# Chunked RWKV-7 scan on one Trainium2 core: the triangular inverse built from fresh products, with joined moving operands

## The chip, the cores and the metric

The kernel runs on one core of one Trainium2 chip. The metric is device time in microseconds (us) for one launch; the kernel before takes 6053.59 us (median of 3 runs, 6050.33 to 6060.71). TensorE is PE in the rows below (PEld is its weight load), VectorE is DVE, ScalarE is ACT, GpSimd is POOL and SyncE is SP.

## The reference, cut to what matters

The reference is one inference step of a two-layer backbone. Every layer has attention heads and an RWKV-7 time mixing side by side, then a PEER retrieval over 16384 experts. The change touches only the time mixing, a delta-rule recurrence that the reference runs token by token in both directions, 8 heads of 64 channels each:

```
def _rwkv_step(S, inp):
    r, w, kk, a, k, v = inp
    sk = jnp.einsum('bdhvk,bdhk->bdhv', S, kk)
    S = S * w[..., None, :] - sk[..., :, None] * (kk * a)[..., None, :] + v[..., :, None] * k[..., None, :]
    return S, jnp.einsum('bdhvk,bdhk->bdhv', S, r)
...
s_final, y = lax.scan(_rwkv_step, s0.astype(jnp.float32), xs)
y = y[:, :, 0] + jnp.flip(y[:, :, 1], axis=1)
```

## The kernel before, in words

A layer is a row of stages with a barrier between them: norm, input projection, attention, the scan (`rwkv_scan`, L941), output projection, experts. The two layers are one loop body run twice, so every scan instruction below runs in both layers.

The scan takes 640 tokens in 5 tiles of 128 tokens. A tile is two chunks of 64 tokens, in the two halves of the partitions; with 8 heads that is 16 blocks of 64 x 64. The two directions are two *streams*, whose instructions alternate on every engine; each has four PSUM banks. A tile runs like this:

- Head of the tile: five pair products (L1194) between aT, bT, kT and rT, which are the keys, rates and queries scaled with decays. 16 matmuls make one product. `quads` orders them over all four 64 x 64 quarters of PE. DVE masks the results out of PSUM (`masked`, L1080). aT, bT and kT are transposed on PE (L1217) and copied by ACT (`tokens`).
- Levels: a chunk needs the inverse of a 64 x 64 unit triangular matrix. It is kept as M and its transpose MT and doubled in five levels. A level makes X = PT M (PE, L1202, `chunk_product`), ACT copies X out of PSUM, PE makes MT X and X MT, and DVE subtracts these from M and MT (`update`). A chunk product is 16 matmuls on two quarters of PE. POOL masks LT for the next levels (`level_mask`).
- Tail: za and zq (MT times a_tok and q1), then A, R, b and y0 (L1211, `to_channels`, quads again), then two chunk steps of the state S and of the output (L1312, L1320).

The inputs of the next tile are made under the levels. ACT exponentiates the decays into W (`decays`, three instructions for each stream, called under levels 2 and 3); DVE multiplies them into aT, WC and bT (`ab`, after its updates of levels 3 and 4); POOL makes kT and rT (`rk`). Each engine runs its instructions in the order in which the code issues them, and an instruction whose semaphore is not up holds all that stand behind it on that engine. PE's instructions of the scan are fully unrolled over the five tiles.

Of the kernel before, what the change touches and what calls it, by code (L numbers as in the profile page):

```python
# [49 lines left out]
N_MASKS = 3 + LEVELS  # L50
# [844 lines left out]
def rwkv_stream(nc, s, w, d):  # L895
# [14 lines left out]

    home = w.home[d]
    W = home["W"].rearrange("p (n b t) -> p n b t", n=3, t=P)
    st.W_in, st.W_inv, st.W_ex = W[:, 0], W[:, 1], W[:, 2]
    st.aT, st.bT, st.kT, st.rT = (channels(home[n]) for n in ("aT", "bT", "kT", "rT"))
    st.LT, st.PT0, st.PT1, st.FT, st.GT = (blocks(home[n]) for n in ("LT", "PT0", "PT1", "FT", "GT"))
    st.M, st.MT, st.X, st.a_tok, st.q1 = (blocks(home[n]) for n in ("M", "MT", "X", "a_tok", "q1"))
    st.nb, st.kt = blocks(home["nb"]), blocks(home["kt"])
    st.za, st.zq = st.PT0, st.PT1
    st.rr = channels(home["X"])
    st.A = home["LT"].rearrange("p (c b k) -> p c b k", c=2, k=CHUNK)  # L920
    st.sum = home["a_tok"][:, 0:256]
# [5 lines left out]
    def mask(k):  # L927
        return w.masks[:, d, k, :]

    st.mask = lambda k: bcast(mask(k), 1, HEADS)  # L930
    st.mask4 = lambda k: bcast(bcast(mask(k), 1, RB), 1, 2)
# [9 lines left out]
def rwkv_scan(nc, s, w, layer):  # L941
# [3 lines left out]
    names = ["init_in", "w_ready", "ab_ready", "rk_ready", "prod_done", "prod_taken", "tr_done", "tr_taken", "q1_done",  # L945
             "q1_taken", "pt_ready", "x_done", "x_taken", "mx_done", "mtx_done", "m_ready", "mt_ready", "za_done",
             "zq_done", "za_taken", "zq_taken", "a_done", "a_taken", "r_done", "r_taken", "b_done", "y0_done",
             "y0_taken", "s_done", "ys_done", "st_ready", "ys_taken", "out_done", "chain"]
    streams = [rwkv_stream(nc, s, w, d) for d in range(2)]
    quads = ((0, 0), (1, 1), (0, 1), (1, 0))  # L950
    with stage(nc, *["r%d_%s" % (d, n) for d in range(2) for n in names]) as (block, *sems):
# [18 lines left out]

        @block.scalar
        def _(act):
# [10 lines left out]
            def tokens(st, i, n, dst, bank, sign):  # L983
                act.wait_ge(st.e["tr_done"], 3 * i + n)
                nc.scalar.activation(dst.rearrange("p (h b) k -> p h b k", h=2),
                                     st.ps[:, bank, :].rearrange("p (b h k) -> p h b k", h=2, k=CHUNK), ACT.Copy,
                                     scale=sign).then_inc(st.e["tr_taken"], 1)

            def take_q1(st, i):
                act.wait_ge(st.e["q1_done"], i + 1)  # L990
                nc.scalar.activation(st.q1, st.ps[:, 1, :].rearrange("p (j v) -> p j v", v=CHUNK),
                                     ACT.Copy).then_inc(st.e["q1_taken"], 1)

            def take_x(st, i, lv):
                act.wait_ge(st.e["x_done"], 5 * i + lv)
                nc.scalar.activation(st.X, st.ps[:, 0, :].rearrange("p (j v) -> p j v", v=CHUNK),
                                     ACT.Copy).then_inc(st.e["x_taken"], 1)

            def take_zq(st, i):
                act.wait_ge(st.e["zq_done"], i + 1)  # L1000
                nc.scalar.activation(st.zq, st.ps[:, 2, :].rearrange("p (j v) -> p j v", v=CHUNK),
                                     ACT.Copy).then_inc(st.e["zq_taken"], 1)

            def take_a(st, i):
                act.wait_ge(st.e["a_done"], i + 1)
                for c in range(2):
                    nc.scalar.activation(st.A[:, c].rearrange("p b k -> p (b k)"), st.ps[:, 3 * c, 0:256],
                                         ACT.Copy).then_inc(st.e["a_taken"], 1)
# [3 lines left out]
            for i in range(TILES):  # L1012
                for n, bank, sign in ((1, 0, 1.0), (2, 1, -1.0), (3, 0, 1.0)):
                    for st in streams:
                        tokens(st, i, n, (st.a_tok, st.nb, st.kt)[n - 1], bank, sign)
                for st in streams:
                    take_q1(st, i)
                for lv in range(1, LEVELS):
                    for st in streams:
                        take_x(st, i, lv)  # L1020
                    if lv in (2, 3) and i + 1 < TILES:
                        decays(streams[lv - 2], i + 1)
                for st in streams:
                    take_zq(st, i)
                for st in streams:
                    take_a(st, i)

        @block.gpsimd
        def _(pool):
            def level_mask(st, i, lv):  # L1030
                e = st.e
                if lv == 1:
                    pool.wait_ge(e["prod_taken"], 5 * i + 1)
                elif lv == 2:
                    pool.wait_ge(e["q1_done"], i + 1)
                else:
                    pool.wait_ge(e["x_done"], 5 * i + lv - 2)
                nc.gpsimd.tensor_tensor((st.PT0, st.PT1)[lv % 2], st.LT, st.mask(4 + lv),
                                        ALU.mult).then_inc(e["pt_ready"], 1)

# [14 lines left out]
            for i in range(TILES):  # L1055
                for lv in range(1, LEVELS):
                    for st in streams:
                        level_mask(st, i, lv)
                if i + 1 < TILES:
                    for n in range(2):  # L1060
                        for st in streams:
                            rk(st, i + 1, n)

        @block.vector
        def _(dve):
            v = nc.vector
            links = [Chain(dve, st.e["chain"]) for st in streams]
# [10 lines left out]
            def masked(st, i, done, dst, bank, half, k):  # L1078
                dve.wait_ge(st.e["prod_done"], 3 * i + done)
                v.tensor_tensor(dst.rearrange("p (h b) t -> p h b t", h=2),  # L1080
                                st.ps[:, bank:bank + 2, 256 * half:256 * half + 256].rearrange("p h (b t) -> p h b t", b=RB),
                                st.mask4(k), ALU.mult).then_inc(st.e["prod_taken"], 1)

            def update(st, i, lv):
                e = st.e
                if lv < LEVELS - 1:
                    dve.wait_ge(e["mx_done"], 4 * i + lv)
                    dve.wait_ge(e["m_ready"], 5 * i + lv)
                    v.tensor_tensor(st.M, st.M, st.ps[:, 2, :].rearrange("p (j t) -> p j t", t=CHUNK),
                                    ALU.subtract).then_inc(e["m_ready"], 1)  # L1090
                dve.wait_ge(e["mtx_done"], 5 * i + lv)
                dve.wait_ge(e["mt_ready"], 6 * i + lv)
                v.tensor_tensor(st.MT, st.MT, st.ps[:, 3, :].rearrange("p (j t) -> p j t", t=CHUNK),
                                ALU.subtract).then_inc(e["mt_ready"], 1)

            def y_of(st, i):
                return s.x[:, 4:8, token(st, i)].rearrange("p b (c t) -> p c b t", c=2)

            v.memset(streams[0].state[0], 0.0).then_inc(streams[0].e["chain"], 1)
            links[0].n += 1  # L1100
            for st in streams:
                ab(st, 0)
            for i in range(TILES):
                for st in streams:
                    masked(st, i, 1, st.LT, 0, 0, 0)
                for st in streams:
                    masked(st, i, 1, st.PT0, 0, 1, 0)
                for st in streams:
                    masked(st, i, 2, st.M, 2, 0, 3)
                for st in streams:  # L1110
                    masked(st, i, 2, st.FT, 2, 1, 1)
                for st in streams:
                    dve.wait_ge(st.e["prod_taken"], 5 * i + 3)
                    v.tensor_tensor(st.M, st.M, st.ident, ALU.add).then_inc(st.e["m_ready"], 1)
                marks = []
                for st, link in zip(streams, links):
                    marks.append(link.mark(v.tensor_tensor(st.MT, st.LT, st.mask(4), ALU.mult)))
                for st, at in zip(streams, marks):
                    dve.wait_ge(st.e["chain"], at)
                    v.tensor_tensor(st.MT, st.MT, st.ident, ALU.add).then_inc(st.e["mt_ready"], 1)  # L1120
                for st in streams:
                    masked(st, i, 3, st.GT, 2, 0, 2)
                for lv in range(1, LEVELS):
                    for st in streams:
                        update(st, i, lv)
                    if lv == 3 and i + 1 < TILES:
                        ab(streams[0], i + 1)
                    if lv == 4 and i + 1 < TILES:
                        ab(streams[1], i + 1)
                for st in streams:  # L1130
                    dve.wait_ge(st.e["za_done"], i + 1)
                    v.tensor_copy(st.za, st.ps[:, 1, :].rearrange("p (j t) -> p j t", t=CHUNK)).then_inc(st.e["za_taken"], 1)
# [1408 lines left out]
```

## Time and profile before

| what | value |
|---|---|
| runs | 6053.59 us median, 6050.33 to 6060.71 |
| the profiled execution | 6041.68 us, span 6039.9 us, mean granted clock 0.961 |
| PE busy | 5538.2 us (92%), 53444 instructions |
| DVE busy | 3316.2 us (55%) |
| ACT busy | 2205.1 us (37%) |
| POOL busy | 2219.7 us (37%) |

The span is nearly all PE. Most of it is the experts stage. The scan takes the stretch from 523 to 811 us of the span in the first layer and from 3479 to 3766 us in the second. PE matmul ends are modelled, so two matmuls that follow each other overlap in the rows; the distance between the starts is what a product takes from PE. A matmul in fp32 shows as two records, and the counts (x32) are of records.

### The profile page before, as it was taken

How to read it: one execution, taken by the hardware profiler on the slowest of the kernel's cores; microseconds unless marked ns; L12 is line 12 of the kernel's file. 1: busy time of each engine (PE TensorE's matmuls, PEld its weight loads, DVE VectorE, ACT ScalarE, POOL GpSimd, SP SyncE). 2: the span in 40 equal slices, each digit the busy share in tenths (PEclk: the TensorE clock that was granted, in tenths of full speed). 3: DMA queues.
4: the chain of work that ended last, by engine and by line, in shares of the span. 5: the costliest groups of instructions: out<-in, count | busy, mean ns of one | idle time of the engine just before them, and what ended most of it. 6: DMA issues, size and time to landing. Idle time of an engine off the chain costs nothing. (4 is left out here: it accounts for less than half of the span.)

```text
span 6039.9 us, 130192 instructions
## 1 busy us (share of the span) xinstructions
PE 5538.2 (92%) x53444; PEld 5352.4 (89%) x53444; DVE 3316.2 (55%) x6178; ACT 2205.1 (37%) x2717; POOL 2219.7 (37%) x1048
## 2 busy tenths in 40 slices
PE   5877897899999999999979688799999999999999
PEld 2757887899999999999968488699999999999999
DVE  4545547756565146566645465496555541656655
ACT  4433222355555622222224332224555564222221
POOL 0002222365566543343300032225556564334332
PEclk8988998999999999999989799899999999999999
DMA  5200012245555565445411000224555556554553
GB/s 200 81 34 13 5 59 84 96 164 177 175 176 182 165 220 174 163 165 175 142 71 51 19 7 17 84 69 135 177 174 180 176 168 226 167 170 163 170 167 111
DMA packets 304063, 778.41 MB, mean 129 GB/s; under 512 B 23724, under 2 KB 109228, under 8 KB 299496
## 3 DMA queue, kind: packets, MB, share of 16 engines
q1 hardware_dynamic: 303592, 771.81, 37.9%
q8 instruction: 335, 5.49, 0.4%
q14 instruction: 136, 1.11, 0.1%
HBM read 586.38 MB, written 185.34 MB: 128 GB/s over the span
## 5 line engine op out<-in xcount | busy, mean ns | idle before, releaser
L2135 POOL TENSOR_TENSOR ex_v_lo<-ex_v_raw,ex_v_hi 128x1024 fp32r<-128x1024 f32 x256 | 692.1, 2724 | 1071.4 <-ACT ex_v_hi L2041 1071.4
L335 PE MATMUL ex_ps<-tk_h_hi,tk_u_hi 128*128 128x320 f32 x4096 | 966.4, 317 | 44.0 <-POOL tk_u_lo L2123 34.8
L2123 POOL TENSOR_TENSOR tk_u_lo<-tk_u_raw,tk_u_hi 128x1024 fp32r<-128x1024 f32 x256 | 655.5, 2561 | 883.2 <-ACT tk_u_hi L2011 870.5
L335 PE MATMUL ex_ps<-ex_wa_hi,ex_v_hi 128*128 128x320 f32 x4096 | 935.1, 310 | 18.8 <-issue 18.8
L335 PE MATMUL ex_ps<-tk_h_hi,tk_u_lo 128*128 128x320 f32 x4096 | 938.3, 310 | 3.8 <-issue 3.8
L335 PE MATMUL ex_ps<-tk_h_lo,tk_u_hi 128*128 128x320 f32 x4096 | 937.0, 310 | 0.0
L335 PE MATMUL ex_ps<-ex_wa_hi,ex_v_lo 128*128 128x320 f32 x4096 | 934.8, 309 | 0.0
L335 PE MATMUL ex_ps<-ex_wa_lo,ex_v_hi 128*128 128x320 f32 x4096 | 934.7, 309 | 0.0
L2295 DVE TENSOR_TENSOR ex_y<-ex_y,ex_ps 128x640 f32<-128x640 f32 x496 | 405.9, 818 | 671.4 <-PE ex_ps L335 666.7
L335 PEld LDWEIGHTS ex_ps<-tk_h_hi,tk_u_hi 128*128 128x128 f32 x4096 | 680.0, 190 | 46.1 <-POOL tk_u_lo L2123 35.7
L335 PEld LDWEIGHTS ex_ps<-ex_wa_hi,ex_v_hi 128*128 128x128 f32 x4096 | 686.5, 188 | 19.3 <-issue 19.3
L335 PEld LDWEIGHTS ex_ps<-tk_h_hi,tk_u_lo 128*128 128x128 f32 x4096 | 688.0, 189 | 4.8 <-issue 4.8
L335 PEld LDWEIGHTS ex_ps<-tk_h_lo,tk_u_hi 128*128 128x128 f32 x4096 | 689.5, 189 | 0.0
L335 PEld LDWEIGHTS ex_ps<-ex_wa_lo,ex_v_hi 128*128 128x128 f32 x4096 | 686.2, 188 | 0.0
L335 PEld LDWEIGHTS ex_ps<-ex_wa_hi,ex_v_lo 128*128 128x128 f32 x4096 | 686.1, 188 | 0.0
L2254 DVE CUSTOM_DVE_ANT_0 ex_ps<-x,tk_silu 128x512 f32<-128x512 f32 x384 | 346.2, 901 | 611.9 <-DMA x<-in_w_mod_rows 599.8
L2130 POOL TENSOR_TENSOR x<-tk_one_hot,tk_g_hk 128x512 f32<-128x512 bf16 x320 | 556.6, 1745 | 82.0 <-PE ex_ps L1944 77.8
L2035 ACT ACTIVATE tk_grid<-ex_ps 128x512 f32<-128x512 f32 x320 | 356.3, 1113 | 474.3 <-PE ex_ps L1944 474.3
L2041 ACT ACTIVATE ex_v_hi<-ex_v_raw 128x1024 fp32r<-128x1024 f32 x256 | 268.3, 1048 | 693.9 <-PE ex_ps L335 693.9
L2046 ACT ACTIVATE ex_wa_hi<-x 128x640 fp32r<-128x640 f32 x256 | 189.4, 740 | 619.9 <-DVE x L2280 619.9
L2028 ACT ACTIVATE x<-tk_one_hot 128x512 f32<-128x512 bf16 x320 | 391.3, 1223 | 17.0 <-issue 9.1
L2286 DVE TENSOR_TENSOR ex_wa_lo<-x,ex_wa_hi 128x640 fp32r<-128x640 f32 x256 | 374.1, 1461 | 30.4 <-ACT ex_wa_hi L2046 21.3
(341 smaller groups left out, 8333.9 us busy)
## 6 DMA issues: line engine op xcount, KB each, us to landing
tk_u_raw<-in_expert_u SPq DMA_DIRECT2D x256, 512.0 KB, 4.2
ex_v_raw<-in_expert_v SPq DMA_DIRECT2D x256, 512.0 KB, 3.6
act_spill<-tk_act_e SPq DMA_DIRECT2D x256, 320.0 KB, 2.3
grid_scratch<-tk_grid SPq DMA_DIRECT2D x160, 512.0 KB, 5.4
ex_g<-grid_scratch SPq DMA_DIRECT2D x64, 1280.0 KB, 11.0
x<-in_w_mod_rows SPq DMA_DIRECT2D x192, 256.0 KB, 4.6
ex_a<-act_spill SPq DMA_DIRECT2D x32, 1280.0 KB, 7.8
x<-act_spill SPq DMA_DIRECT2D x32, 1280.0 KB, 8.0
```

What stands on the lines that cost most here:

```text
L335: ins = nc.tensor.matmul(out[:, q, 0:HALF], a, b[:, q * HALF:(q + 1) * HALF], start=(first and n == 0), stop=(last and n == 2))
L2028: nc.scalar.activation(on_j[:, n % S], tokens_of(n // B % 2, 1, n % B), ACT.Copy).then_inc(e["onj"], 1)
L2035: nc.scalar.activation(grid[:, half, :, at * B:(at + 1) * B].rearrange("p i t -> p t i"), ps_g[:, n % S], ACT.Copy).then_inc(e["taken"], 1)
L2041: nc.scalar.activation(v_hi[h][:, k], v_raw[:, k], ACT.Copy).then_inc(e["v_hi"], 1)
L2046: nc.scalar.activation(wa_hi[h][:, k], wa[:, k % 2], ACT.Copy).then_inc(e["wa_hi"], 1)
L2123: nc.gpsimd.tensor_tensor(u_lo[:, at % 2], u_raw[:, at % 3], u_hi[:, at % 2].bitcast(F32), ALU.subtract).then_inc(e["u_split"], 1)
L2130: nc.gpsimd.tensor_tensor(on_i[:, n % S], tokens_of(n // B % 2, 0, n % B), bcast(g_hk[:, at], 2, P), ALU.mult).then_inc(e["oni"], 1)
L2135: nc.gpsimd.tensor_tensor(v_lo[h][:, k], v_raw[:, k], v_hi[h][:, k].bitcast(F32), ALU.subtract).then_inc(e["v_split"], 1)
L2254: last = v.tensor_tensor_reduce(ps_m, w_mod[:, n % 2], silu[:, k, n % 2 * 512:n % 2 * 512 + 512], 1.0, 0.0, ALU.mult, ALU.add, tile_sums[: ...
L2286: v.tensor_tensor(wa_lo[h][:, k], wa[:, k % 2], wa_hi[h][:, k].bitcast(F32), ALU.subtract).then_inc(e["wa_split"], 1)
L2295: v.tensor_tensor(yb, yb, new, ALU.add).then_inc(e["y_added"], 1)
```

## The change

The inverse is no longer updated in place. A level makes Q = UT X (X and UT hold the identity and the current corner), DVE multiplies Q with a mask out of PSUM, and that is the next X (`corner`); PE also makes X UT, and ACT copies it out as the next UT (`turned`). Both products of both streams are made as "Q of stream 0, Q of stream 1, transpose of stream 0, transpose of stream 1". There are six Q and five transposes. POOL adds the identity to UT once for each tile instead of masking ten times. The three transposes to tokens stand behind levels 0, 1 and 2.

Operands that share their stationary side now lie side by side, so that one matmul moves 128 columns: a with (b, k), b with (a, r), M with (nf), a_tok with wf, PT with wf. q1, za and zq go, and with them the second terms of b and y0. b, y0 and the two state steps accumulate in the same PSUM banks, so DVE's extra additions go too.

```diff
 ACT
-                for lv in range(1, LEVELS):
-                    for st in streams:
-                        take_x(st, i, lv)
-                    if lv in (2, 3) and i + 1 < TILES:
-                        decays(streams[lv - 2], i + 1)
+                for lv in range(1, LEVELS):
+                    for st in streams:
+                        turned(st, i, lv)
+                    if lv <= 3:
+                        for st in streams:
+                            tokens(st, i, lv, (st.a_tok, st.nf[:, :, 0, :], st.kg[:, :, 0, :])[lv - 1], (1.0, -1.0, 1.0)[lv - 1])
+                    elif i + 1 < TILES:
+                        decays(streams[lv - 4], i + 1)
 DVE
+            def corner(st, i, lv):
+                dve.wait_ge(st.e["q_done"], LEVELS * i + lv)
+                cut(st.X[lv % 2], one_bank(st, 0), st.mask4(5 + lv), st.e["x_ready"])
...
+                for st in streams:
+                    e = st.e
+                    dve.wait_ge(e["ap_done"], i + 1)
+                    cut(st.X0, by_head(st, 0, 0), st.mask4(5), e["x_cut"])
+                    dve.wait_ge(e["lf_done"], i + 1)
+                    cut(st.UT, by_head(st, 2, 0), st.mask4(0), e["ut_cut"])
+                    dve.wait_ge(e["x_cut"], i + 1)
+                    v.tensor_tensor(st.X0, st.X0, st.ident, ALU.add).then_inc(e["x_ready"], 1)
+                for st in streams:
+                    cut(st.PT, by_head(st, 0, 1), st.mask4(3), st.e["p_taken"])
+                    cut(st.nf[:, :, 1, :], by_head(st, 2, 1), st.mask4(1), st.e["f_taken"])
+                for st in streams:
+                    dve.wait_ge(st.e["kr_done"], i + 1)
+                    cut(st.kg[:, :, 1, :], by_head(st, 2, 0), st.mask4(2), st.e["kr_taken"])
                 for lv in range(1, LEVELS):
                     for st in streams:
-                        update(st, i, lv)
-                    if lv == 3 and i + 1 < TILES:
-                        ab(streams[0], i + 1)
-                    if lv == 4 and i + 1 < TILES:
-                        ab(streams[1], i + 1)
+                        corner(st, i, lv)
+                    if lv in (3, 4) and i + 1 < TILES:
+                        ab(streams[lv - 3], i + 1)
...
+                for st in streams:
+                    dve.wait_ge(st.e["pw_done"], i + 1)
+                    dve.wait_ge(st.e["kr_taken"], i + 1)
+                    v.tensor_tensor(twin_pairs(st.kg), twin_pairs(st.kg), whole(st), ALU.subtract).then_inc(st.e["kg_ready"], 1)
 PE
+                    pair_products(st, 0, st.aT, st.bk).then_inc(e["ap_done"], 1)
...
+                    pair_products(st, 2, st.bT, st.ar).then_inc(e["lf_done"], 1)
                 for st in streams:
+                    pe.wait_ge(st.e["f_taken"], i + 1)
+                    pe.wait_ge(st.e["ut_cut"], i + 1)
+                    pair_product(st, 2, st.kT, st.rT).then_inc(st.e["kr_done"], 1)
+                for lv in range(LEVELS):
                     for st in streams:
                         e = st.e
+                        pe.wait_ge(e["x_ready"], LEVELS * i + lv + 1)
+                        pe.wait_ge(e["ut_ready"], LEVELS * i + lv + 1)
+                        if lv == 0:
+                            pe.wait_ge(e["p_taken"], i + 1)
+                        chunk_product(st, 0, st.UT, st.X[lv % 2]).then_inc(e["q_done"], 1)
+                    if lv < LEVELS - 1:
+                        for st in streams:
+                            chunk_product(st, 1, st.X[lv % 2], st.UT).then_inc(st.e["qt_done"], 1)
...
+                    twin_product(st, st.M, st.nf).then_inc(st.e["wf_done"], 1)
...
+                            last = mm(st.ps[rows(h), 2 + c, P * b:P * b + P], st.a_tok[rows(c), j, :],
+                                      st.wf[rows(c), j].rearrange("p n t -> p (n t)"), start=True, stop=True)
+                    last.then_inc(e["ar_done"], 1)
+                    twin_product(st, st.PT, st.wf).then_inc(e["pw_done"], 1)
```

The change moves instructions on all engines. Three places follow as they stand in program order.

On DVE, levels 3 to 5 of the first tile, before (M0 and MT0 are the inverse and its transpose of stream 0, W0 the decays, aT0, WC0 and bT0 the inputs of the next tile; a 1 is stream 1):

```order
L1089 TENSOR_TENSOR rw_M0<-rw_M0,rw_ps 128x512
L1093 TENSOR_TENSOR rw_MT0<-rw_MT0,rw_ps 128x512
L1089 TENSOR_TENSOR rw_M1<-rw_M1,rw_ps 128x512
L1093 TENSOR_TENSOR rw_MT1<-rw_MT1,rw_ps 128x512
L1072 TENSOR_TENSOR rw_aT0<-rw_W0,mix 128x512
L1075 COPY rw_WC0<-rw_W0 128x8
L1076 TENSOR_TENSOR rw_bT0<-rw_W0,z 128x512
L1089 TENSOR_TENSOR rw_M0<-rw_M0,rw_ps 128x512
```

The same place on DVE now (X00 and X10 are the two buffers of X of stream 0, X01 and X11 those of stream 1; ar and bk hold aT and bT):

```order
L1063 TENSOR_TENSOR rw_X10<-rw_ps,rw_masks 128x512
L1063 TENSOR_TENSOR rw_X11<-rw_ps,rw_masks 128x512
L1056 TENSOR_TENSOR rw_ar0<-rw_W0,mix 128x512
L1059 COPY rw_WC0<-rw_W0 128x8
L1060 TENSOR_TENSOR rw_bk0<-rw_W0,z 128x512
L1063 TENSOR_TENSOR rw_X00<-rw_ps,rw_masks 128x512
L1063 TENSOR_TENSOR rw_X01<-rw_ps,rw_masks 128x512
L1056 TENSOR_TENSOR rw_ar1<-rw_W1,mix 128x512
L1059 COPY rw_WC1<-rw_W1 128x8
L1060 TENSOR_TENSOR rw_bk1<-rw_W1,z 128x512
L1063 TENSOR_TENSOR rw_X10<-rw_ps,rw_masks 128x512
L1063 TENSOR_TENSOR rw_X11<-rw_ps,rw_masks 128x512
```

`ab` kept its place: it stands after level 3 (stream 0) and level 4 (stream 1), ahead of the next level's work.

On ACT, the copies of the levels and the decays W0 and W1 of the next tile, before (X0 and X1 are the copies of X, one pair for each level from 1 to 5):

```order
L996 ACTIVATE rw_X0<-rw_ps 128x512
L996 ACTIVATE rw_X1<-rw_ps 128x512
L996 ACTIVATE rw_X0<-rw_ps 128x512
L996 ACTIVATE rw_X1<-rw_ps 128x512
L980 ACTIVATE rw_W0<-cum 128x512 x3
L996 ACTIVATE rw_X0<-rw_ps 128x512
L996 ACTIVATE rw_X1<-rw_ps 128x512
L980 ACTIVATE rw_W1<-cum 128x512 x3
```

On ACT now, from the third pair of copies on (UT0 and UT1 are the transposed products; the rows begin with the third pair, which is followed by the last transpose to tokens):

```order
L1003 ACTIVATE rw_UT0<-rw_ps 128x512
L1003 ACTIVATE rw_UT1<-rw_ps 128x512
L993 ACTIVATE rw_kg0<-rw_ps 128x8x64
L993 ACTIVATE rw_kg1<-rw_ps 128x8x64
L1003 ACTIVATE rw_UT0<-rw_ps 128x512
L1003 ACTIVATE rw_UT1<-rw_ps 128x512
L988 ACTIVATE rw_W0<-cum 128x512 x3
L1003 ACTIVATE rw_UT0<-rw_ps 128x512
L1003 ACTIVATE rw_UT1<-rw_ps 128x512
L988 ACTIVATE rw_W1<-cum 128x512 x3
```

The decays moved from behind the second and third pair of copies to behind the fourth and fifth.

On PE, the head of a tile and level 0 now (ar and bk are the joined operands; 64x2x64 is a moving operand of 128 columns; moving operand last):

```order
L1177 MATMUL rw_ps<-rw_bk0,rw_ar0 64x2x64 x16
L1177 MATMUL rw_ps<-rw_bk1,rw_ar1 64x2x64 x16
L1177 MATMUL rw_ps<-rw_ar0,rw_bk0 64x2x64 x16
L1177 MATMUL rw_ps<-rw_ar1,rw_bk1 64x2x64 x16
L1169 MATMUL rw_ps<-rw_ar0,rw_bk0 64x64 x16
L1169 MATMUL rw_ps<-rw_ar1,rw_bk1 64x64 x16
L1188 MATMUL rw_ps<-rw_X00,rw_UT0 64x64 x16
L1188 MATMUL rw_ps<-rw_X01,rw_UT1 64x64 x16
L1188 MATMUL rw_ps<-rw_UT0,rw_X00 64x64 x16
L1188 MATMUL rw_ps<-rw_UT1,rw_X01 64x64 x16
L1200 MATMUL rw_ps<-ident,rw_ar0 128x128 x4
L1200 MATMUL rw_ps<-ident,rw_ar1 128x128 x4
```

Before, eight transposes of each stream's aT and bT stood between the first pair products and the product of kT and rT (L1169 now); they have moved behind it, into the levels. In the whole body the scan has 3480 matmuls on PE now and 4920 before.

## Rows read from the trace of the kernel before

**Rows 1.** Waits of PE in the first layer's scan: line, releaser, total us, times, longest.
```profile
PE rw_ps L1211 <- issue: 14.5, 13, 1.9
...
PE rw_ps L1194 <- issue: 7.7, 7, 2.0
```

**Rows 2.** Timeline of PE (start, length, idle before): first product of tiles, second layer.
```profile
3479.12 1.13 PE L1194 MATMUL rw_ps<-rw_aT,rw_bT 64*64 64x64 f32 x32 [1.44 <-DVE rw_bT L1076]
...
3535.86 0.53 PE L1194 MATMUL rw_ps<-rw_aT,rw_bT 64*64 64x64 f32 x21
...
3708.49 0.69 PE L1194 MATMUL rw_ps<-rw_aT,rw_bT 64*64 64x64 f32 x32
```

**Rows 3.** Timeline of PE: issue waits in one tile of the first layer.
```profile
688.68 0.27 PE L1211 MATMUL rw_ps<-rw_PT,rk 64*64 64x64 f32 x1 [1.65 <-issue]
...
692.15 0.27 PE L1211 MATMUL rw_ps<-rw_FT,rw_PT 64*64 64x64 f32 x1 [1.38 <-issue]
```

**Rows 4.** Timeline: the end of a tile's head, level 1 and the start of level 2.
```profile
592.05 1.16 PE L1194 MATMUL rw_ps<-rw_rT,rw_kT 64*64 64x64 f32 x64
593.14 1.09 PE L1217 MATMUL rw_ps<-ident,rw_kT 128*128 128x128 f32 x8
...
596.09 2.03 PE L1202 MATMUL rw_ps<-rw_M,rw_PT 64*64 64x64 f32 x64
597.95 1.10 PE L1202 MATMUL rw_ps<-rw_X,rw_MT 64*64 64x64 f32 x32
598.89 1.10 PE L1202 MATMUL rw_ps<-rw_MT,rw_X 64*64 64x64 f32 x32
599.10 0.69 DVE L1089 TENSOR_TENSOR rw_M<-rw_M,rw_ps 128x512 f32<-128x512 f32 x1 [2.12 <-PE rw_ps L1202]
```

**Rows 5.** Timeline of PE: 128 moving columns on half the array, attention stage.
```profile
511.35 0.64 PEld L818 LDWEIGHTS at_ps_o<-at_pt,at_vs 128*64 128x64 f32 x12 [0.17 <-issue]
...
511.95 0.25 PEld L818 LDWEIGHTS at_ps_o<-at_pt,at_cv 128*64 128x64 f32 x4
```

**Rows 6.** Timeline: DVE masks two streams in the head of a tile.
```profile
590.90 1.28 DVE L1080 TENSOR_TENSOR rw_FT<-rw_ps,rw_masks 128x512 f32<-128x512 f32 x2
```

**Rows 7.** Timeline: decays on ACT under level 2, `ab` on DVE after level 3.
```profile
603.77 0.60 ACT L996 ACTIVATE rw_X<-rw_ps 128x512 f32<-128x512 f32 x1 [0.34 <-PE rw_ps L1202]
604.26 1.67 ACT L980 ACTIVATE rw_W<-cum 128x512 f32<-128x512 f32 x3
...
613.71 0.69 DVE L1072 TENSOR_TENSOR rw_aT<-rw_W,mix 128x512 f32<-128x512 f32 x1
```

**Rows 8.** Timeline: decays, `rk`, `ab` and the first product at the scan's start.
```profile
519.93 3.25 ACT L980 ACTIVATE rw_W<-cum 128x512 f32<-128x512 f32 x6 [7.83 <-PEq L73]
...
521.17 1.27 POOL L1050 TENSOR_TENSOR rw_kT<-rw_W,mix 128x512 f32<-128x512 f32 x1 [133.58 <-ACT rw_W L980]
521.65 0.81 DVE L1075 COPY rw_WC<-rw_W 128x8 f32<-128x8 f32 x1 [0.36 <-ACT rw_W L980]
...
523.11 1.14 PE L1194 MATMUL rw_ps<-rw_aT,rw_bT 64*64 64x64 f32 x32 [9.79 <-DVE rw_bT L1076]
```

**Rows 9.** Groups of DVE: the addition of 128 x 640 out of PSUM.
```profile
L2295 DVE TENSOR_TENSOR ex_y<-ex_y,ex_ps 128x640 f32<-128x640 f32 x496 | 405.9, 818 | 671.4 <-PE ex_ps L335 666.7
```

**Rows 10.** PE by stretch: us, busy (instructions), granted clock, DMA share, GB/s.
```profile
571.10:573.00 1.90, 0.01 (x2) 1.00 0.00 0
573.40:576.70 3.30, 3.04 (x116) 0.50 0.02 5
811.20:814.50 3.30, 0.03 (x1) 1.00 0.12 40
815.70:819.00 3.30, 3.30 (x8) 0.50 0.94 329
3765.70:3768.90 3.20, 0.00 (x0) 0.89 0.12 41
3768.30:3775.00 6.70, 6.07 (x12) 0.50 0.76 262
```

More of the change, by code:

```diff
@@ new lines, in advance @@
+                def advance(st, n):
+                    e, c = st.e, st.order[n]
+                    now = first_state(st, i) if n == 0 else st.state[1]
+                    dve.wait_ge(e["s_done"], 2 * i + n + 1)
+                    if now is st.init:
+                        dve.wait_ge(e["init_in"], 16)
+                    elif i or n:
+                        dve.wait_ge(e["st_ready"], 2 * i + n)
+                    else:
+                        dve.wait_ge(e["cleared"], 1)
+                    if st.d == 0 and i == 1 and n == 1:
+                        dve.wait_ge(e["out_done"], 16)
+                    v.tensor_tensor(st.state[1 - n], st.ps[:, c, 0:256], now, ALU.add).then_inc(e["s_taken"], 1)
@@ new lines, in decay @@
+                def decay(st, n):
+                    dve.wait_ge(st.e["s_taken"], 2 * i + n + 1)
+                    new = st.state[1 - n].rearrange("p (b v) -> p b v", b=RB)
+                    if st.d == 1 and i == TILES - 2 and n == 1:
+                        v.memset(new, 0.0).then_inc(st.e["st_ready"], 1)
+                    else:
+                        v.tensor_tensor(new, new, bcast(st.WC[:, i % 2, st.order[n]], 2, CHUNK),
+                                        ALU.mult).then_inc(st.e["st_ready"], 1)
@@ L1183, in _ @@
+                for st in streams:
+                    decay(st, 1)
         @block.tensor
@@ L1188, in rows, with pair_product @@
                 return slice(CHUNK * n, CHUNK * n + CHUNK)
[L1190 removed]
+            def pair_product(st, bank, left, right):
                 for b in range(RB):
                     for h, c in quads:
[L1194 to L1196 removed]
+                        last = mm(by_head(st, bank, 0)[rows(c), h, b, :], left[rows(h), b, rows(c)],
+                                  right[rows(h), b, rows(c)], start=(b == 0), stop=(b == RB - 1))
+                return last
@@ new lines, in pair_products, with chunks @@
+            def pair_products(st, bank, left, right):
+                for b in range(RB):
+                    for h, c in quads:
+                        last = mm(st.ps[rows(c), bank + h, :].rearrange("p (n b t) -> p n b t", n=2, b=RB)[:, :, b, :],
+                                  left[rows(h), b, rows(c)], right[rows(h), :, b, rows(c)], start=(b == 0),
+                                  stop=(b == RB - 1))
+                return last
+            def chunks():
+                return [(j, c) for j in range(HEADS) for c in range(2)]
@@ L1198, in chunk_product @@
             def chunk_product(st, bank, left, right):
-                for j in range(HEADS):
-                    for c in range(2):
-                        last = mm(st.ps[rows(c), bank, rows(j)], left[rows(c), j, :], right[rows(c), j, :], start=True,
-                                  stop=True)
-                return last
-            def to_channels(st, banks, terms):
-                for b in range(RB):
-                    for n, (left, right) in enumerate(terms):
-                        for h, c in quads:
-                            last = mm(st.ps[rows(h), banks[c], rows(b)], left(c, h * RB + b), right(c, h * RB + b),
-                                      start=(n == 0), stop=(n == len(terms) - 1))
-                return last
@@ L1215, in to_tokens @@
-            def to_tokens(st, bank, src):
-                for b in range(RB):
-                    last = tr(st.ps[:, bank, b * P:(b + 1) * P], src[:, b, :], s.ident[:])
-                last.then_inc(st.e["tr_done"], 1)
-            def head(ap):
-                return lambda c, j: ap[rows(c), j, :]
-            def value(st, i):
-                tok = s.v_tok[:, st.tile[i], :]
-                return lambda c, j: tok[rows(c), (j % RB) * P + (j // RB) * CHUNK:(j % RB) * P + (j // RB) * CHUNK + CHUNK]
+                for j, c in chunks():
+                    last = mm(st.ps[rows(c), bank, rows(j)], left[rows(c), j, :], right[rows(c), j, :], start=True, stop=True)
@@ new lines, in chunk_product, with twin_product, to_tokens @@
+                return last
+            def twin_product(st, left, right):
+                for j, c in chunks():
+                    last = mm(st.ps[rows(c), j // RB, P * (j % RB):P * (j % RB) + P], left[rows(c), j, :],
+                              right[rows(c), j].rearrange("p n t -> p (n t)"), start=True, stop=True)
+                return last
+            def to_tokens(st, src):
+                for b in range(RB):
+                    last = tr(st.ps[:, 3, b * P:(b + 1) * P], src[:, b, :], s.ident[:])
+                last.then_inc(st.e["tr_done"], 1)
@@ L1227, in _, with value @@
+            def value(st, i, c, j):
+                return s.v_tok[rows(c), st.tile[i], (j % RB) * P + (j // RB) * CHUNK:(j % RB) * P + (j // RB) * CHUNK + CHUNK]
             for i in range(TILES):
```

317 lines of the change are left out of this document (111 added, 206 removed).

## The prediction

> **What bounds the kernel now.** The page's busy table comes first: PE is busy 92% of the span, so the question inside the scan is what PE does and what it waits for. The list of waits of PE, taken over one layer's scan, is to be read for who released PE: it is nearly all "issue", 14.5 us at L1211 and 7.7 us at L1194 [rows 1], which no other engine explains. The timeline of PE gives the period of a tile: its first product starts at 3479.12 in the second layer, tile 2 at 3535.86, tile 5 at 3708.49 [rows 2], so a middle tile takes (3708.49 - 3535.86) / 3 = 57.5 us, and ten tiles make about a tenth of the span.
>
> Inside a level PE is never idle: products on two quarters follow each other at 597.95, 598.89 and, from the pair that starts at 596.09, 0.93 us each [rows 4]. I call this c = 0.93. Pair products on four quarters cost 593.14 - 592.05 = 1.09 us for two, so q = 0.54 each [rows 4]. The "issue" waits stand only where quad products follow each other: 1.65 and 1.38 us, 3.47 us apart [rows 3]. Between them lie 128 matmul records, with their weight loads 256 instructions. In the levels the same 256 instructions need 128 / 32 x 0.93 = 3.7 us, a little more than 3.47, and there is no such wait. I read them as PE's code arriving no faster than that. They fall on the tail of one tile and the head of the next, four such places in a layer: 22.2 / 4 = 5.6 us each.
>
> **What goes, for one tile (both streams).** Chunk products before: q1 2, five levels 28, za and zq 4, together 34. Now: six Q and five transposes for two streams 22, and four products of 128 columns (wf, pw). The trace has no 64-row product of 128 columns. Its bounds are one narrow product and two. The nearest row moves 128 columns over half the array: 12 records in 0.60 us, 50 ns each [rows 5], against 0.93 / 32 = 29 ns here. That is nearer to two, and I take two: 8 units, in all 30. Saved: 4 x 0.93 = 3.7 us. Quads: the five first products stay equal under the same rule (two wide and one narrow for each stream); A, R, b and y0 had 12, now ar counts 4 and b and y0 4. Saved: 4 x 0.54 = 2.2 us. Transposes and state steps stay. PE work: -5.9 us; were wide products as cheap as narrow ones, 7.0 us more (4c and 6q).
>
> Issue waits: a wide product takes twice as long for the same instructions, and long runs of narrow quads are gone. I take all 5.6 us away; bounds 0 and 5.6.
>
> **What comes: the head.** Transposes no longer fill PE here. Counted from the tile's first product, PE ends the four wide products at 4 x 2q = 4.3. DVE can cut UT of stream 0 at 3.5 (its product, the third, ends at 3.2; a result reaches DVE 0.2 to 0.3 after the next product's start, 599.10 against 598.89 [rows 4]). Then seven DVE instructions of 0.64 (two took 1.28, the first of a row 0.69 [rows 6]) end at 8.0 with the cut of nf of stream 0; they hold X + I, the stream-1 cuts and both PT. Only then may kT rT of stream 0 start, and that of stream 1 after two more, 1.28 later. PE stands idle 8.0 - 4.3 = 3.7 us and, after a product of 0.54, 0.8 more: +4.5. Behind the product of stream 1 stands Q of level 0, so nothing fills it. The bound below is 3.0, if DVE's state work of the tile before is done earlier. POOL's addition to UT (1.3 us) ends before that and is hidden.
>
> **What comes: two waits in the levels.** This is the largest term. Before, the decays of the next tile left ACT under level 2 (604.26) and `ab` on DVE used them at 613.71 without a wait [rows 7]. Now ACT has them behind its fourth pair of copies of UT, which PE makes in its level 3 (PE counts levels from 0), while DVE still has `ab` of stream 0 right behind the corners of level 3 and ahead of those of level 4. So: PE ends X UT of level 3; ACT copies it (0.27 + 0.5); then come three exponentials; DVE stands in `ab` until they are there; behind `ab` waits the corner of level 4, whose product has long been done; and PE's next instruction is Q of level 4, which needs that corner. Nothing else stands in PE's queue that could go first. The chain has a pattern in the trace: at the scan's start ACT begins at 519.93, POOL begins kT at 521.17, DVE's small copy waits beside it (0.81 us) and PE starts at 523.11, 3.18 us after ACT began [rows 8]. With the copy ahead and the corner (0.65) behind: 0.76 + 3.13 + 0.65 = 4.55 us of idle PE, where it had none. Did the small copy cost nothing, it would be 3.7. The same happens with stream 1 between levels 4 and 5: 9.1 us for a tile (7.4 to 9.1). The last tile of a layer has no next one and no such wait. That a level now has one evacuation on its path and not two earns nothing, since PE never waited in a level.
>
> **What comes: the tail.** The subtraction from kg has 1024 elements; by 818 ns for 640 [rows 9] and 0.69 for 512 it takes 1.2 us. PE ends pw of stream 1, makes b of stream 0 and waits for the second subtraction (0.27 + 1.2 - 0.54 = 0.9), then briefly for rr: +1.4.
>
> Sum for a tile: -5.9 - 5.6 + 4.5 + 9.1 + 1.4 = +3.5; the last of a layer, without the 9.1, -5.6. Eight and two: 28.0 - 11.2 = +17 us, with the clock as it was.
>
> **The clock.** Inside the first layer's scan PE never waited longer than 2.0 us for issue [rows 1], and with one of these waits the granted clock went from 1.00 (2.4 GHz) to the low level: after 1.9 us of waiting (571.1 to 573.0) PE ran at 0.50, 1.2 GHz, from 573.4 to 576.7 [rows 10]. After the scan's end PE idles 3.3 and 3.2 us, and then runs at half clock for 3.3 and 6.7 us, though busy [rows 10]. The new stretches of 4.55 and 3.7 us are longer than each of these. I expect a half-clock stretch after nearly every one. Half a clock costs half the stretch: 1.6 to 3.3 us. Part of it falls into the idle time itself, so I take 2.0 for a level wait and 1.4 for the head (where kT rT waits anyway): 16 x 2.0 + 10 x 1.4 = 46 us. The Trainium skill says the same (TensorE: Matmul & The Clock Gate, "Why this matters for your kernels"): idle gaps between bursts of matmuls put the clock back to the low level, so that gaps are to be avoided. The trace agrees with it at the three places above, and this rule speaks against the change.
>
> Total: 17 + 46 = +63 us on the profiled execution of 6041.7 (span 6039.9 and 1.8 around it, neither touched otherwise), 6105 us. The median of the runs is 12 us above that execution, so I forecast 6053.6 + 63 = 6117 us.
>
> **Rivals.**
> - *The clock holds.* The waits are as above, but PE keeps 2.4 GHz: 6053.6 + 17 = 6071 us (6056 to 6085). For it: two issue waits of about 2 us left the clock alone. Against: both waits over 3 us in [rows 10] did not.
> - *Joined operands are cheap.* If a product costs by its matmuls and not by its columns, 7.0 us go from each tile, of which the head hides 1.5 behind DVE: 55 to 70 us in all, 6047 to 6062 us, no change. It decides once a wide product on two quarters takes less than 1.3 us. Against: 50 ns for 128 columns [rows 5]. The Trainium skill has a rule of this kind (TensorEngine Tiling, "Instruction Overhead"): each matmul carries some 60 cycles however few columns it moves; joining 160 matmuls of a tile would save an estimated 4 us by it. The trace disagrees for this form: 64 records in 1.09 us [rows 4] are 17 ns each, less than those cycles alone.
> - *Faster: the level waits are not there.* One mechanism decides it: ACT's exponentials end before DVE comes to `ab`, because ACT passes its fourth pair of copies early enough. Then 16 x (4.55 + 2.0) = 105 us fall away and the levels give back what the smaller count saves: 6117 - 105 = 6012 us. It would need the exponentials to start 4 us earlier than PE's level 3 ends; the order on ACT forbids that, and only a misreading of it would allow it.
> - *The change doesn't do what it says*: PE's matmuls of the scan fall from 4920 to 3480 in the code, so this rival is out.
>
> **How the numbers follow.** Forecast (waits and clock) 0.60, with its own range 6085 to 6150; clock holds 0.17; joined operands cheap 0.12; no level waits 0.11. Runs of this kernel lie within 0.2% (12 us) of each other, and that is what a measurement tells from no change. Below 6041: the last rival and the lower end of the cheap one, 0.14. Between 6041 and 6066: part of the second and third, 0.13. Above: 0.73. The range 6040 to 6150 leaves out the last rival and a little at both ends. Unknown sizes inside it: wide products (0 to -7.0 us a tile), issue waits (0 to -5.6), the clock (0 to 3.3 us for each new wait).
>
> **What would show it.** Right: `ab`'s first multiplication on DVE waits for ACT's exponentials in eight tiles, about 4.5 us of idle PE ahead of Q of levels 4 and 5 with DVE as releaser, half clock behind them, last tiles near 50 us, other tiles over 62, almost no "issue" in the list of waits of PE, wide products at 1.8 us. Wrong: middle tiles under 57 us, or DVE without a wait at `ab`; or a granted clock near 1.00 through the scan, which would bring the first rival.

## The result, and the profile after

The changed kernel takes 6094.12 us (median; 6087.11 to 6096.59), the kernel before 6052.61 in the same comparison: a ratio of 1.0064, 95% interval 1.0047 to 1.0082. It is 41.5 us slower; the forecast was +63. The profiled execution took 6092.47 us, its span 6090.7 at a mean granted clock of 0.950 (before 6041.68, 6039.9 and 0.961). PE is busy for 5523.3 us in 47684 instructions, 14.9 us less and 5760 fewer than before.

PE's waits in the first layer's scan come first, to be held against [rows 1] (line, releaser, total us, times, longest):

```profile
PE rw_ps L1188 <- DVE rw_X L1063: 34.4, 8, 4.3
PE rw_ps L1169 <- DVE rk L1063: 19.3, 10, 3.5
PE rw_ps L1177 <- DVE rw_bk L1060: 11.5, 2, 10.1
PE rw_ps L1262 <- DVE rw_kg L1111: 4.3, 5, 0.9
```

"issue" is gone from the list, and DVE has taken its place: eight waits of 4.3 us ahead of Q (the levels), ten in the head (two a tile, the longer one 3.5), five in the tail. The third row is the scan's start, 11.2 before. ("issue" stands for a wait that nothing in the profile ends.) Who releases the eight stands in the timeline of a middle tile:

```profile
616.33 0.60 ACT L1003 ACTIVATE rw_UT<-rw_ps 128x512 f32<-128x512 f32 x1 [2.31 <-PE rw_ps L1188]
...
627.07 0.60 ACT L1003 ACTIVATE rw_UT<-rw_ps 128x512 f32<-128x512 f32 x1 [0.34 <-PE rw_ps L1188]
627.57 1.67 ACT L988 ACTIVATE rw_W<-cum 128x512 f32<-128x512 f32 x3
628.22 0.69 DVE L1056 TENSOR_TENSOR rw_ar<-rw_W,mix 128x512 f32<-128x512 f32 x1 [7.23 <-ACT rw_W L988]
628.79 1.26 POOL L1035 TENSOR_TENSOR rw_bk<-rw_W,mix 128x512 f32<-128x512 f32 x1 [23.75 <-ACT rw_W L988]
629.27 0.81 DVE L1059 COPY rw_WC<-rw_W 128x8 f32<-128x8 f32 x1 [0.35 <-ACT rw_W L988]
630.00 0.68 DVE L1060 TENSOR_TENSOR rw_bk<-rw_W,z 128x512 f32<-128x512 f32 x1
630.60 1.28 DVE L1063 TENSOR_TENSOR rw_X<-rw_ps,rw_masks 128x512 f32<-128x512 f32 x2
631.33 3.68 PE L1188 MATMUL rw_ps<-rw_X,rw_UT 64*64 64x64 f32 x64 [4.31 <-DVE rw_X L1063]
```

DVE stands 7.23 us in `ab` (L1056) for the exponentials, which ACT could make only behind the copy of 627.07; the corner at 630.60 comes behind `ab`, and Q at 631.33 behind the corner. In [rows 7] the same exponentials began at 604.26 and `ab` at 613.71 with no wait. At 616.33 ACT had been idle for 2.31 us, room enough for 1.67 us of exponentials.

The clock, by stretches (us, PE busy (instructions), granted clock, DMA share, GB/s): one ahead of the wait, the wait, the two that follow it, and the two scans whole.

```profile
612.30:626.00 13.70, 13.70 (x382) 1.00 0.02 4
627.00:631.30 4.30, 0.03 (x2) 0.92 0.01 2
631.30:634.80 3.50, 3.47 (x64) 0.50 0.02 5
634.80:638.00 3.20, 3.20 (x68) 0.59 0.00 0
...
529.90:840.10 310.20, 250.61 (x6840) 0.88 0.01 3
3509.10:3820.10 311.00, 251.52 (x6840) 0.88 0.01 3
```

PE ran at 1.00 before the wait; behind it the 64 records of the Q pair, at 0.50 (1.2 GHz), take 3.47 us instead of the 1.86 of [rows 4]. Over windows of 1 us, (1 - granted clock) x 2 adds up to 147.4 us at the low level in the two scans; before it was 21.9. From their first product to their last the scans take 310.1 and 311.0 us, before 288.1 and 289.9 (the second one from 3475.7): +43.1 of the 50.8 us between the spans; the medians lie 41.5 apart.

### The profile page after: what moved, and what is told of

The parts are those of the page before. It is cut to its first block and busy times, and to the rows that moved or that the text cites. A ratio compares the mean times of both kernels' runs of the same rounds, so it can differ in the third digit from the quotient of the medians.

```text
span 6090.7 us, 118166 instructions
## 1 busy us (share of the span) xinstructions
PE 5523.3 (91%) x47684; PEld 5332.0 (88%) x47684; DVE 3271.1 (54%) x6040; ACT 2192.6 (36%) x2677; POOL 2127.6 (35%) x968
## 5 line engine op out<-in xcount | busy, mean ns | idle before, releaser
L2101 POOL TENSOR_TENSOR tk_u_lo<-tk_u_raw,tk_u_hi 128x1024 fp32r<-128x1024 f32 x256 | 640.3, 2502 | 881.2 <-ACT tk_u_hi L1989 872.5
L335 PEld LDWEIGHTS ex_ps<-ex_wa_hi,ex_v_hi 128*128 128x128 f32 x4096 | 686.1, 188 | 19.3 <-issue 19.3
L2108 POOL TENSOR_TENSOR x<-tk_one_hot,tk_g_hk 128x512 f32<-128x512 bf16 x320 | 571.5, 1792 | 77.0 <-PE ex_ps L1922 72.3
```

The lines of the kernel that those rows point to most:

```text
L335: ins = nc.tensor.matmul(out[:, q, 0:HALF], a, b[:, q * HALF:(q + 1) * HALF], start=(first and n == 0), stop=(last and n == 2))
L2101: nc.gpsimd.tensor_tensor(u_lo[:, at % 2], u_raw[:, at % 3], u_hi[:, at % 2].bitcast(F32), ALU.subtract).then_inc(e["u_split"], 1)
L2108: nc.gpsimd.tensor_tensor(on_i[:, n % S], tokens_of(n // B % 2, 0, n % B), bcast(g_hk[:, at], 2, P), ALU.mult).then_inc(e["oni"], 1)
```

## The experiments

Theory: the next tile's exponentials come late on ACT, DVE's `ab` holds up the corners behind it, PE idles and then runs at half clock; these waits and the head's eat more than the smaller count of products saves. Rivals: the half clock has another cause than the idling; the wide products cost the time; the waits only move.

**Decays early.** On ACT alone:

```diff
-                    elif i + 1 < TILES:
-                        decays(streams[lv - 4], i + 1)
+                    if lv in (2, 3) and i + 1 < TILES:
+                        decays(streams[lv - 2], i + 1)
```

> The changed kernel with ACT's three decays for the next tile issued behind the 2nd and 3rd pair of turned copies, as the kernel before had them behind its 2nd and 3rd pair, instead of behind the 4th and 5th. Theory (the two level waits per tile and the half clock behind them are the loss): DVE's ab finds its factors ready, the corners of levels 4 and 5 come in time, and the 16 waits of 4.31 us (69 us) go; of the half clock 3.5 to 7 us of every stretch behind such a wait lie at 1.2 GHz in the trace, worth 1.7 to 3.5 us each, 27 to 56 us. So 5970 to 6000 us, faster than both kernels. Rival 1 (the head wait and its clock are the loss, the level waits only move): another wait of about 4 us takes their place, within 20 us of 6094. Rival 2 (the extra products of the new algebra are the loss): 6025, the waits gone but the clock no better.

Measured: 5987.87 us, ratio to before 0.9888 (0.9873 to 0.9903), 106 us less than the change as made. PE's waits in the first scan:

```profile
PE rw_ps L1169 <- DVE rk L1063: 18.1, 8, 3.5
PE rw_ps L1177 <- DVE rw_bk L1060: 11.5, 2, 10.1
PE rw_ps L1262 <- DVE rw_kg L1111: 4.3, 5, 0.9
PE rw_ps L1177 <- issue: 0.4, 1, 0.4
```

The level waits are gone and nothing of their size came for them; the middle tiles go from 62 to 65 us to 51. Two moved calls turn a loss into a gain.

**Decays late, `ab` later.** ACT as in the change; DVE makes `ab` of stream 0 behind level 5, of stream 1 behind the wf copies:

```diff
-                    if lv in (3, 4) and i + 1 < TILES:
-                        ab(streams[lv - 3], i + 1)
+                    if lv == 5 and i + 1 < TILES:
+                        ab(streams[0], i + 1)
...
                     v.tensor_copy(st.wf[:, RB:HEADS].rearrange("p b n t -> p (b n t)"), st.ps[:, 1, :]).then_inc(st.e["w_high"], 1)
+                if i + 1 < TILES:
+                    ab(streams[1], i + 1)
```

> The changed kernel with ACT's decays left where they are, late, and DVE's ab moved back instead: of stream 0 behind the corners of level 5, of stream 1 behind the wf copies. Theory (ACT's lateness hurts only because the corners stand behind ab in DVE's order): the level waits go as in the run with the early decays, and with them the half clock behind them, 5980 to 6005 us (the kg subtractions may come up to 0.9 us later per tile, 8 us). Rival (ACT itself is what everything waits for, through POOL's k and r of the next tile): the wait moves to the head of the next tile, about 4 us in 8 tiles with its clock, 6025 to 6060 us.

Measured: 5987.72 us, 0.9897 (0.9882 to 0.9912). The same time from the other end of the coupling, and the same list of waits (18.1, 11.6 and 4.3 us). ACT's lateness alone costs nothing; what cost was an instruction that waits for ACT standing ahead of one that PE waits for.

**Filler in the waits.** Four products into a bank that is free, ahead of Q of levels 4 and 5; nothing reads them:

```diff
                 for lv in range(LEVELS):
+                    if lv >= 4 and i + 1 < TILES:
+                        for st in streams:
+                            pe.wait_ge(st.e["tr_taken"], 3 * i + 3)
+                            chunk_product(st, 3, st.PT, st.a_tok)
+                            chunk_product(st, 3, st.PT, st.a_tok)
```

> The changed kernel with four chunk products into the free bank 3 put on PE ahead of Q of levels 4 and 5 (nothing reads what they write): 64 extra products of a stream pair, 3.7 us at the full clock, inside each level wait of 4.31 us. The wait stays, PE is just not idle in it. If the half clock behind the waits comes from PE's idling: the wait shown shrinks to 0.6 us, the Q pair behind it takes 1.9 instead of 3.5 us, and the kernel gains 1.7 to 3.5 us per wait, 27 to 56 us: 6038 to 6067 us. If the half clock has another cause than the idling (rival), the stretches stay, and the fillers at 1.2 GHz take longer than the wait that covers them: 6094 to 6150 us.

Measured: 6057.82 us, 1.0003 (0.9994 to 1.0012). PE in a middle tile, then the stretch of the Q pair (columns as above):

```profile
618.62 3.90 PE L1188 MATMUL rw_ps<-rw_a_tok,z 64*64 64x64 f32 x128
623.11 2.08 PE L1188 MATMUL rw_ps<-rw_X,rw_UT 64*64 64x64 f32 x64 [0.58 <-DVE rw_X L1063]
625.02 2.03 PE L1188 MATMUL rw_ps<-rw_UT,rw_X 64*64 64x64 f32 x64
```

```profile
623.10:625.00 1.90, 1.89 (x64) 1.00 0.04 9
```

The chain on ACT and DVE is as late as before (3.9 + 0.58 us), but the Q pair behind it runs at 1.00 and takes 1.91 us again (625.02 - 623.11). Useless work in the gap saves 36.3 us, and it removes 82.0 us at the low level (147.4 to 65.4): 0.44 us for each. (The two scans alone are 32.4 us shorter, 0.40 us for each.) The run with the early decays, with 64.9 us at the low level, lost as many, so its 106 us part into 69 of waits and some 36 of clock. The rival on the clock falls.

**Wide products split.** Every product of 128 moving columns made as two of 64 (the same for the head's, and for A and R):

```diff
-                    last = mm(st.ps[rows(c), j // RB, P * (j % RB):P * (j % RB) + P], left[rows(c), j, :],
-                              right[rows(c), j].rearrange("p n t -> p (n t)"), start=True, stop=True)
+                    for n in range(2):
+                        at = P * (j % RB) + CHUNK * n
+                        last = mm(st.ps[rows(c), j // RB, at:at + CHUNK], left[rows(c), j, :], right[rows(c), j, n, :],
+                                  start=True, stop=True)
```

> The changed kernel with every product of 128 moving columns issued as two of 64 (head, wf, A and r, PT by wf). Theory (a wide product costs two narrow ones, and the issue waits of the kernel before came from the number of PE instructions): no change in busy time, 192 more matmuls per tile, and issue waits of PE where the halves run faster than their code arrives: 0 to 3 us per tile, 6094 to 6125 us. Rival (joined operands are cheap): the head's and the tail's products take longer by their cheap half, 0.4 us or more for each pair, 4 us per tile: 6130 us or more, with the wide products' time visibly less than twice that of the narrow ones.

Measured: 6134.00 us, 1.0130 (1.0115 to 1.0146): the rival's number. The trace gives it to the other side. The split adds 160 matmuls a tile (3200 records in all), not 192. Its waits in the first scan:

```profile
PE rw_ps L1189 <- DVE rw_X L1063: 34.4, 8, 4.3
PE rw_ps L1169 <- DVE rk L1063: 16.5, 7, 3.5
...
PE rw_ps L1178 <- issue: 9.0, 7, 2.1
PE rw_ps L1267 <- DVE rw_kg L1111: 2.8, 4, 0.8
PE rw_ps L1293 <- issue: 1.6, 2, 0.9
PE rw_ps L1302 <- issue: 1.4, 2, 0.9
```

Issue is back, 28.6 us in both scans with the smaller rows, and 27.3 us more at the low level, 12 us by the 0.44 above: 40.6 us. The run is 39.9 slower and waits 8.3 less in head and tail, which leaves 7.6 us, 0.8 a tile, for the products themselves. A and R and then PT by wf of stream 0 at full clock, first split, then (the changed kernel) joined:

```profile
582.07 1.15 PE L1258 MATMUL rw_ps<-rw_wf,rw_a_tok 64*64 64x64 f32 x61
...
584.87 1.55 PE L1258 MATMUL rw_ps<-rw_wf,rw_a_tok 64*64 64x64 f32 x61
```

```profile
585.51 1.08 PE L1253 MATMUL rw_ps<-rw_wf,rw_a_tok 64*64 64x128 f32 x30
586.43 1.80 PE L1194 MATMUL rw_ps<-rw_wf,z 64*64 64x128 f32 x30
...
588.13 1.08 PE L1253 MATMUL rw_ps<-rw_wf,rw_a_tok 64*64 64x128 f32 x30
```

2.80 us against 2.62: joining saves 0.18 us on these two of a tile's ten wide products; five such pairs would be 0.9, near the 0.8. The other side had the issue waits right (2.9 us a tile, 0 to 3 expected) and left out the clock. Not all of those 27.3 us are owed to the new waits. Half, 13.6 us, lie behind the level waits of the third tile in both layers, which are no longer than before. One of them (4.30 us in both kernels), first in the changed kernel, where it ends at 695.98, then in the split one, where it ends at 699.86:

```profile
695.50:698.80 3.30, 2.82 (x52) 0.50 0.02 5
699.00:705.60 6.60, 2.29 (x79) 1.00 0.00 0
```

```profile
698.70:705.40 6.70, 5.54 (x104) 0.50 0.01 2
```

With the same wait, the low stretch is twice as long. The other half lies at the head of four tiles, where an issue wait of 1.6 to 2.1 us now stands ahead of the head's own wait. Why a stretch is the short or the long one stays open.

**The old kernel with the late decays.** One piece of the change in the kernel before:

```diff
-                    if lv in (2, 3) and i + 1 < TILES:
-                        decays(streams[lv - 2], i + 1)
+                    if lv in (4, 5) and i + 1 < TILES:
+                        decays(streams[lv - 4], i + 1)
```

> The kernel before, with one thing of the change alone: ACT's decays of the next tile behind its 4th and 5th pair of evacuations instead of the 2nd and 3rd. Theory: the same chain (exponentials, ab, then the update that PE waits for) takes 3.8 us from the exponentials' start here too, but at level 4 PE has four chunk products of 0.93 us to make meanwhile and waits some 0.6 us, and at level 5 two, and waits about 2.4 us: 3 us in 8 tiles, 24 us, and up to 16 for the clock behind the longer one: 6075 to 6100 us. Rival (the lateness costs only in the new algebra, the old levels hide it): within 10 us of 6054. Second rival (each wait costs as much as in the changed kernel): 6054 + 69 + 37 = 6160 us.

Measured: 6079.68 us, 1.0051 (1.0038 to 1.0065), +27. PE's waits in the first scan that [rows 1] has not:

```profile
PE rw_ps L1202 <- DVE rw_MT L1093: 9.1, 4, 2.4
...
PE rw_ps L1202 <- DVE rw_M L1089: 2.6, 4, 0.7
```

2.4 and 0.7 us, as worked out from the products that PE still has. The order on ACT costs in either algebra; the new one has fewer products to lay over it, and pays 34.4 / 4 = 8.6 us a tile instead of (9.1 + 2.6) / 4 = 2.9.

**The head reordered**, on top of the early decays. DVE: X0 and PT of both streams, then UT and X0 + I, then nf. PE: straight to level 0, the kr product behind level 3 (DVE cuts it behind the corners of level 5):

```diff
 PE
-                for st in streams:
-                    pe.wait_ge(st.e["f_taken"], i + 1)
-                    pe.wait_ge(st.e["ut_cut"], i + 1)
-                    pair_product(st, 2, st.kT, st.rT).then_inc(st.e["kr_done"], 1)
...
+                        if lv == 3:
+                            pe.wait_ge(st.e["tr_taken"], 3 * i + 3)
+                            pair_product(st, 2, st.kT, st.rT).then_inc(st.e["kr_done"], 1)
```

> As the run with the early decays, and the head in another order: DVE cuts X0 and PT as soon as the first pair of products is done, then UT, and adds the identity to X0, and cuts nf last; PE goes from the head's products straight to level 0 (the kr product, which waits for the nf cut, moves to level 3 and its cut behind the corners of level 5). Theory: PE then waits only for UT's cut and POOL's addition of the identity (about 0.3 + 0.8 us instead of 3.54 + 0.50), so 3 us per tile less, and the 4 us at half clock behind the head (2 us) become fewer: 30 to 50 us below the run with the early decays, 5925 to 5965 us. Rival: DVE's chain is as long in any order and the wait shows at level 0 or at the first corners instead: within 10 us of the run with the early decays.

Measured: 5973.32 us, 0.9868 (0.9852 to 0.9883): 14.6 us less than with the early decays alone, half of the least expected. The head of a tile, on all engines:

```profile
583.21 0.68 DVE L1063 TENSOR_TENSOR rw_UT<-rw_ps,rw_masks 128x512 f32<-128x512 f32 x1
...
583.97 3.33 POOL L1043 TENSOR_TENSOR rw_UT<-rw_UT,rw_ident 128x512 f32<-128x512 f32 x2 [7.82 <-DVE rw_UT L1063]
...
585.71 1.15 PE L1190 MATMUL rw_ps<-rw_X,rw_UT 64*64 64x64 f32 x32 [2.80 <-issue]
587.39 1.97 PE L1190 MATMUL rw_ps<-rw_X,rw_UT 64*64 64x64 f32 x32 [0.53 <-issue]
```

The wait became one for POOL: UT of stream 0 is cut only at 583.21, behind X0 and PT of both streams, POOL's two additions take 1.67 us each, and PE starts as the first ends (583.97 + 1.67 = 585.64). The profile calls that "issue"; POOL's row beside it tells it from the waits of [rows 3], which end with no such row.

**The head, one stream after the other**, on top of the run before. DVE makes all four instructions of stream 0 first, PE makes both products of level 0 for stream 0 before stream 1:

```diff
-                    dve.wait_ge(st.e["ap_done"], i + 1)
-                    cut(st.X0, by_head(st, 0, 0), st.mask4(5), st.e["x_cut"])
-                    cut(st.PT, by_head(st, 0, 1), st.mask4(3), st.e["p_taken"])
-                for st in streams:
                     e = st.e
+                    dve.wait_ge(e["ap_done"], i + 1)
+                    cut(st.X0, by_head(st, 0, 0), st.mask4(5), e["x_cut"])
+                    cut(st.PT, by_head(st, 0, 1), st.mask4(3), e["p_taken"])
...
-                    if lv < LEVELS - 1:
+                        if lv == 0:
+                            chunk_product(st, 1, st.X[0], st.UT).then_inc(e["qt_done"], 1)
+                    if 0 < lv < LEVELS - 1:
```

> As the run with the early decays and the reordered head, with DVE making all four instructions of stream 0 (X0, PT, UT, X0 + I) before those of stream 1, and PE making Q and its transposed twin of level 0 of stream 0 before those of stream 1. In the reordered head PE waits 2.80 us and then 0.53 for POOL's addition of the identity to UT (it starts 0.09 us behind DVE's cut of UT and takes 1.7 us; the profile shows the wait as issue). Theory: UT of stream 0 is cut 1.2 us earlier, PE starts level 0 that much earlier, and the second stream has twice the time: 1.2 us in ten tiles and up to 1 us of clock each, 5950 to 5965 us. Rival: stream 1's chain on DVE and POOL sets the end either way, within 5 us of 5973.

Measured: 5951.56 us, 0.9837 (0.9823 to 0.9850), the fastest: 101 us below the kernel before, 143 below the change as made. PE's waits in the first scan, then the two scans whole (columns as above):

```profile
PE rw_ps L1178 <- DVE rw_bk L1060: 11.6, 2, 10.2
PE rw_ps L1189 <- issue: 9.7, 10, 1.9
...
PE rw_ps L1266 <- DVE rw_kg L1112: 4.3, 5, 0.9
```

```profile
525.20:766.20 241.00, 225.06 (x6840) 0.98 0.02 4
3433.10:3674.10 241.00, 225.33 (x6840) 0.98 0.02 4
```

Both scans run at a granted clock of 0.98, 17.2 us at the low level in the two. The head's wait is 1.9 us a tile, and again it ends as POOL's addition does (580.28 + 1.65 = 581.93):

```profile
580.28 1.65 POOL L1043 TENSOR_TENSOR rw_UT<-rw_UT,rw_ident 128x512 f32<-128x512 f32 x1 [6.25 <-DVE rw_UT L1063]
...
582.03 1.15 PE L1189 MATMUL rw_ps<-rw_X,rw_UT 64*64 64x64 f32 x32 [1.85 <-issue]
```

## Why the prediction was right, and which size was off

The mechanism was the forecast one in the level waits, the head, the tail and the clock; the total was 20 us too high. By term, over both scans (measured from the lists of waits; the second scan's rows are alike; the clock by the 0.44 of the filler run):

| term | forecast | measured |
|---|---|---|
| level waits | 16 x 4.55 = +73 | 2 x 34.4 = +69 |
| head | 10 x 4.5 = +45 | 19.3 + 19.1 = +38 |
| tail | 10 x 1.4 = +14 | 2 x 4.3, less 2.2 waited before = +6 |
| issue waits | -56 | 25.7 + 28.1 before, now none = -54 |
| clock | +46 | (147.4 - 21.9) x 0.44 = +55 |
| PE work | -59 | what is left of +43: -71 |

- *Level waits*: place, releaser and length as worked out. The rival "the level waits are not there" was priced at 105 us; taking them away gave 106. Last tiles take 51 us, the others 62 to 69, as the prediction said.
- *Clock*: the idling is the cause, which the filler shows; each of the 16 level waits has a half-clock stretch. 36 us for the level waits (32 forecast). The Trainium skill's rule (TensorE: Matmul & The Clock Gate, "Why this matters for your kernels"), that idle gaps set the clock back, holds here: filling the gaps gave the clock back.
- *Head*: 3.54 + 0.50 in place of 3.7 + 0.8. The prediction was right that DVE's order sets it; POOL's addition took 1.65 us, not 1.3, and was hidden until the order was mended.
- *Tail*: the 0.9 us for the second subtraction came (0.86), the wait for rr that made it 1.4 did not, and the state steps had waited 1.1 us a scan before.
- *Issue waits*: -56 against -54 is partly luck. The prediction's own rows have 22.2 us a layer at four places, 44 us in two layers, and its sum takes 5.6 us for all ten tiles. The two lines that it names had 45.7 us in both scans; 8.1 us at other lines, which it did not count, made up most of the difference. The reading that PE's code comes no faster than 256 instructions in 3.47 us was argued then. The changed kernel has no such wait, and more, narrower matmuls bring them back: that fits it, and no run tests the code's arrival itself.
- *PE work*, the largest error, is a size: "That is nearer to two, and I take two." A wide product on two quarters takes 1.70 us (586.43 to 588.13 above), not 1.86; a wide quad takes 0.90 in the head (1.80 us for two, by the rows below) and 0.92 in A and R (585.51 to 586.43), not 1.08. A tile has four of the first kind and six quads, four in the head and two in A and R: 0.64 + 0.72 + 0.32 = 1.7 us, 17 us in ten tiles. That covers the 12 us by which PE work is off; as this row is what the others leave (-67 with the clock at 0.40), the rest is within its roughness. The bound came from an attention row on other quarters, and was rounded up.

```profile
597.86 0.33 PE L1177 MATMUL rw_ps<-rw_bk,rw_ar 64*64 64x128 f32 x2
...
599.66 1.97 PE L1177 MATMUL rw_ps<-rw_ar,rw_bk 64*64 64x128 f32 x64
```

- *Joined operands cheap* is refuted as a rival: 1.70 us is above its 1.3. The figure of the Trainium skill for each matmul (TensorEngine Tiling (Array Packing), "Instruction Overhead") would make the 160 added matmuls a tile of the split run cost an estimated 4 us; measured are 0.8, and the rest of the run's +4.0 us a tile is waits and clock.
- The 7.7 us by which the profiled spans differ outside the scans, where the code is the same, are of the size of the spread there: the kernels with the changed scan have 5463 to 5470 us outside it, the two with the old scan 5462.

## What to carry to other kernels

When an algorithm gets shorter on the bound engine, redo the schedule of what was hidden under it: look for an instruction that waits for another engine and stands, in an in-order queue, ahead of one that the bound engine needs. Price a wait twice, once as idle time and once for the clock behind it, and test the second part by filling the gap with work that nobody reads. When a time lands on a theory's number, read the waits before believing that theory.

## What was not expected of the hardware

- Each us at the low level cost 0.40 (scans) to 0.44 us (medians); the levels being 1.2 and 2.4 GHz, 0.5 would be the most. Part of each stretch falls into the wait itself, as the 0.92 of 627.00 to 631.30 shows.
- The half-clock stretch behind one and the same wait of 4.3 us lasted over 6.7 us in the split run and ended after some 3.4 in the changed kernel: a wait's length alone does not give the price of its clock. No run here shows what decides it.
